# Softmax masks of a decoder trunk: from an added mask matmul to a minimum on VectorE

**Trace summary.** One profiled execution on the slowest core, in us unless ns is written; L12 is line 12 of the kernel. 1 busy time (PEld: TensorE's weight loads), 2 busy tenths in 40 slices (PEclk: granted clock), 3 DMA queues, 4 the chain that ended last, 5 costly groups with the idle time before them and its releaser, 6 DMA issues.

```text
span 2782.7 us, 53609 instructions; the slowest of 8 cores (2747.6 to 2782.7 us)
## 1 busy us (share of the span) xinstructions
PE 2501.9 (90%) x16249; PEld 1428.8 (51%) x16249; DVE 1515.7 (54%) x3176; ACT 1331.4 (48%) x3322; POOL 846.9 (30%) x1292
## 2 busy tenths in 40 slices
PE   2678897999999989999999999989898889999898
PEld 1345554565555545555555555545454445555454
DVE  0334444555655567555666554555465445567556
ACT  1555454555556533455555534454356555543312
POOL 2433232223334210334344302222243554420000
PEclk8799999999999999999999999999999889999999
DMA  9628787669677988589979762263225322245622
GB/s 143 104 95 137 154 191 190 167 166 194 149 152 134 196 191 244 158 195 183 178 156 189 191 222 72 99 185 138 91 100 170 119 84 77 57 122 167 200 98 95
DMA packets 268468, 414.15 MB, mean 149 GB/s; under 512 B 73264, under 2 KB 189152, under 8 KB 258400
## 3 DMA queue, kind: packets, MB, share of 16 engines
q1 hardware_dynamic: 170160, 334.44, 37.1%
q0 software_dynamic: 98032, 76.29, 22.9%
HBM read 396.65 MB, written 143.65 MB: 194 GB/s over the span
## 4 chain that ended last, share of the span: by engine, by line
PE 66%; DMA 10%; ACT 8%; issue 6%; DVE 5%; POOL 3%; SPq 1%; ACTq 0%; DVEq 0%; POOLq 0%
PE MB L1192 17%; PE MB L1200 17%; PE FB L972 13%; PE BB L1105 5%; DMA w_in_sb<-w_in 2%; PE FB L993 1%; PE FB L1017 1%; PE FB L1019 1%; DMA w_ub<-wu 1%; DMA wu<-w_up 1%; PE BB L977 1%; PE FB L1024 1%; POOL ft L1834 1%; ACT uT L1445 1%; DMA w_db<-wd 1%
## 5 line engine op out<-in xcount | busy, mean ns | idle before, releaser
L1192 PE MATMUL MB<-hTm,wu 128*128 128x384 bf16 (+4 forms) x4608 | 713.6, 300 | 53.2 <-DMA wu<-w_up 17.9
L1200 PE MATMUL MB<-wd,uT 128*128 128x512 bf16 (+1 forms) x2880 | 731.2, 383 | 21.6 <-DVE xacc L1684 10.1
L972 PE MATMUL FB<-w_in_sb,hT 128*128 128x512 bf16 (+1 forms) x2504 | 569.5, 372 | 53.5 <-DMA w_in_sb<-w_in 42.4
L1684 DVE SCALAR_TENSOR_TENSOR xacc<-MB,r2t,xacc 128x512 f32<-128x512 f32 (+1 forms) x720 | 531.5, 745 | 145.3 <-PE MB L1200 133.9
L1677 DVE TENSOR_TENSOR uT<-uT 128x384 bf16<-128x384 bf16 (+4 forms) x576 | 262.8, 458 | 611.0 <-ACT uT L1445 608.8
L1192 PEld LDWEIGHTS MB<-hTm,wu 128*128 128x128 bf16 x4608 | 423.7, 99 | 284.6 <-issue 79.8
L1445 ACT ACTIVATE uT<-MB 128x384 bf16<-128x384 f32 (+4 forms) x576 | 244.7, 427 | 518.8 <-PE MB L1192 516.8
L1200 PEld LDWEIGHTS MB<-wd,uT 128*128 128x128 bf16 (+1 forms) x2880 | 268.9, 100 | 289.6 <-issue 49.3
L972 PEld LDWEIGHTS FB<-w_in_sb,hT 128*128 128x128 bf16 x2504 | 244.2, 100 | 306.9 <-issue 83.3
L1225 ACT ACTIVATE ft<-FB,sstat 128x512 f32<-128x512 f32 x135 | 92.7, 687 | 244.0 <-PE FB L972 237.1
L1105 PE MATMUL BB<-w_o_sb,tq 128*128 128x512 bf16 x720 | 176.7, 391 | 3.2 <-ACT tq L1370 2.9
(11 more groups left out here) (210 smaller groups left out, 3467.8 us busy)
## 6 DMA issues: line engine op xcount, KB each, us to landing
wu<-w_ub SPq DMA_DIRECT2D x128, 512.0 KB, 5.1
wd<-w_db SPq DMA_DIRECT2D x64, 1024.0 KB, 6.8
X<-x SPq DMA_DIRECT2D x53, 512.0 KB, 5.4
xp<-X SPq DMA_DIRECT2D x45, 512.0 KB, 4.9
xacc<-xp SPq DMA_DIRECT2D x43, 512.0 KB, 5.9
x<-xacc SPq DMA_DIRECT2D x32, 512.0 KB, 5.5
w_ub<-w_up POOLq DMA_DIRECT2D x32, 512.0 KB, 16.7
w_db<-w_dn POOLq DMA_DIRECT2D x16, 1024.0 KB, 27.1
```

The lines of the kernel that those rows point to most:

```text
L972: ins = e.matmul(FB[fb % 2][:, 0:c1 - c0], lhsT=hT[:, kc, :], rhs=w_in_sb[:, kc, c0:c1], start=(kc == 0), stop=(kc == 7))
L1192: ins = e.matmul(MB[m % 3][:, 0:ntok], lhsT=wu[:, kc, f0:f0 + 128], rhs=hTm[:, kc, s['c0']:s['c0'] + ntok], start=(kc == 0), stop=(kc == 7))
L1200: ins = e.matmul(MB[m % 3][0:np_, :], lhsT=uT[s['ui']][:, fc, s['off']:s['off'] + np_], rhs=wd[:, fc, half * 512:(half + 1) * 512], start= ...
L1684: e.scalar_tensor_tensor(out=xh, in0=MB[m % 3][0:np_, :], scalar=r2t[0:np_, t['g']:t['g'] + 1], in1=xh, op0=ALU.mult, op1=ALU.add).then_in ...
```

**Old kernel.**

| | before |
|---|---|
| time, median of 3 runs | 2776.61 us (2773.87 to 2812.44) |
| profiled execution: time / span of its slowest core | 2783.8 / 2782.7 us |
| TensorE matmuls busy | 2501.9 us (90%), x16249 |
| VectorE busy | 1515.7 us (54%), x3176 |
| ScalarE busy | 1331.4 us (48%) |
| GpSimd busy | 846.9 us (30%) |
| chain that ended last | PE 66%, DMA 10%, ACT 8%, issue 6%, DVE 5%, POOL 3% |

**Reference program.**

```
scores = einsum('bnqkgd,bnskd->bnkgqs', qg, kb) * HEAD_DIM ** -0.5
dist = q_idx[:, :, None] - key_idx[:, None, :]
allowed = (dist >= 0) & (dist <= WINDOW) & (key_idx[:, None, :] >= WINDOW - n_prefix_valid)
scores = where(allowed, scores, -inf)
m = maximum(max(scores), sink)
p = exp(scores - m)
denom = sum(p) + exp(sink - m)
out = einsum('bnkgqs,bnskd->bnqkgd', p / denom, vb)
```

**Patch.** The score matmul now ends its accumulation alone. The exponential runs on unmasked scores, and VectorE then takes the minimum of the exponentials and a table that holds 2^127 where a pair is allowed and 0 where it is not. `PV` waits for that minimum. The numbers that set the order of steps are replaced too (the table `PACE`, of which 14 entries change and 2 are added, is left out here).

```diff
-LAG = 9
+LAG = 8
...
-FRONTS = {'KE': 1, 'H2S': 1, 'OTA': 1, 'SC': 1, 'SU': 0, 'OO': 1, 'AT': 1, 'OTH': 1, 'QE': 0, 'PV': 0, 'OW': 1}
+FRONTS = {'KE': 1, 'H2S': 0, 'OTA': 1, 'SC': 1, 'SU': 0, 'OO': 0, 'AT': 1, 'OTH': 2, 'QE': 0, 'PV': 0, 'OW': 1}
...
-XEARLY = 5
+XEARLY = 3
...
-CAST_RATE = (0, 1, 2, 2, 2, 1, 3, 3, 0)
+CAST_RATE = (0, 0, 2, 0, 2, 0, 1, 2, 0)
...
-    rate_part = {0: 0.585, 1: 0.638, 3: 0.688, 4: 0.462}
-    rate_k, rate_s, rate_f = 1.009, 1.769, 2.061
+    rate_part = {0: 0.585, 1: 0.638, 3: 0.495, 4: 0.456}
+    rate_k, rate_s, rate_f = 0.971, 1.663, 2.028
...
-                    e.matmul(BB[psi][:], lhsT=kT[kp][g][:], rhs=qT[t['par']][:], start=True, stop=False)
-                    e.matmul(BB[psi][:], lhsT=identb[:], rhs=bc(negm[:, s['mk'], :], 1, [128, 4, 128]), start=False, stop=True).then_inc(bb_full.h, bb_full.up((psi, s['u'])))
+                    e.matmul(BB[psi][:], lhsT=kT[kp][g][:], rhs=qT[t['par']][:], start=True, stop=True).then_inc(bb_full.h, bb_full.up((psi, s['u'])))
                 elif kd_ == 'PV':
                     psi, kp, bi, nb = s['psi'], s['kp'], s['bi'], s['nb']
-                    en.wait_ge(bb_done[psi], s['u'])
+                    en.wait_ge(capped, s['n'])
...
+                elif kd_ == 'SC':
+                    psi = s['psi']
+                    en.wait_ge(bb_done[psi], s['u'])
+                    e.tensor_tensor(out=pT[psi][:], in0=pT[psi][:], in1=bc(cap[:, s['mk'], :], 1, [128, 4, 128]), op=ALU.min).then_inc(capped.h, capped.up(s['n']))
...
-    ncur = np.where(s <= t, 0.0, -30000.0).astype(np.float32)
-    nprev = np.where(s >= t, 0.0, -30000.0).astype(np.float32)
-    c['c_negm'] = np.stack([ncur, nprev, np.full((128, 128), -30000.0, np.float32) if role == 0 else nprev], axis=1).astype(np.float32)
+    cur = np.where(s <= t, 2.0 ** 127, 0.0).astype(np.float32)
+    prev = np.where(s >= t, 2.0 ** 127, 0.0).astype(np.float32)
+    c['c_cap'] = np.stack([cur, prev, np.zeros((128, 128), np.float32) if role == 0 else prev], axis=1).astype(np.float32)
```

More of the change, by code:

```diff
@@ L29 @@
 LEAD = 3
-FRONTS = {'KE': 1, 'H2S': 1, 'OTA': 1, 'SC': 1, 'SU': 0, 'OO': 1, 'AT': 1, 'OTH': 1, 'QE': 0, 'PV': 0, 'OW': 1}
-PACE = {'P5': 1.4, 'P0': 1.09, 'NONE': 0.37, 'KP4': 0.71, 'SJ3': 0.85, 'SPV': 1.61, 'OO': 0.6, 'KLN': 1.74, 'KT': 1.15, 'SQK': 0.76, 'AT': 1.12, 'SJ1': 1.01, 'P3': 1.02, 'BG': 0.73, 'P1': 1.07, 'KM': 0.53, 'P2': 1.04, 'SEND': 1.39, 'KP3': 1.64, 'SA': 0.21, 'KSTATS': 0.43, 'H2S': 0.95, 'OTA': 1.17, 'KU': 0.87, 'CUM': 0.91}
-XEARLY = 5
+FRONTS = {'KE': 1, 'H2S': 0, 'OTA': 1, 'SC': 1, 'SU': 0, 'OO': 0, 'AT': 1, 'OTH': 2, 'QE': 0, 'PV': 0, 'OW': 1}
+PACE = {'P5': 1.4, 'P0': 0.87, 'NONE': 0.37, 'KP4': 1.19, 'SJ3': 0.87, 'SPV': 1.61, 'OO': 0.6, 'KLN': 1.72, 'KT': 1.15, 'SQK': 1.89, 'AT': 1.12, 'SJ1': 1.01, 'P3': 1.02, 'BG': 0.73, 'P1': 1.07, 'KM': 0, 'P2': 0.96, 'SEND': 1.41, 'KP3': 0.96, 'SA': 0, 'KSTATS': 0.67, 'H2S': 0.94, 'OTA': 1.17, 'KU': 0.48, 'CUM': 1.22, 'KE': 1.19, 'QT': 0.92}
+XEARLY = 3
 SCALE_AT, BLEND_AT = 'P5', 'BG'
 GROUPS = (3, 3, 5, 6, 5, 6, 5, 6, 6)
-CAST_RATE = (0, 1, 2, 2, 2, 1, 3, 3, 0)
+CAST_RATE = (0, 0, 2, 0, 2, 0, 1, 2, 0)
 CASTS = ([('in', 1, i) for i in range(6)] + [('o', 1, i) for i in range(2)]
@@ L757, in build_program @@
     c_sins = din("c_sins", [128, 8])
-    c_negm = din("c_negm", [128, 3, 128])
+    c_cap = din("c_cap", [128, 3, 128])
     c_mrel = din("c_mrel", [2, 128, 128])
@@ L805, in build_program @@
         role = sb("role", [128, 2])
-        negm = sb("negm", [128, 3, 128], BF16)
+        cap = sb("cap", [128, 3, 128], BF16)
         mrel = sb("mrel", [128, 2, 128]); mkd = sb("mkd", [128, 2, 128]); ma = sb("ma", [128, 2, 128], BF16)
@@ L878, in build_program @@
         bb_full, bb_done = sig('bb_full'), sigs('bb_done', 3, 1)
-        pv_part, foi_done, spv_done = sig('pv_part'), sig('foi_done'), sig('spv_done')
+        pv_part, foi_done, spv_done, capped = sig('pv_part'), sig('foi_done'), sig('spv_done'), sig('capped')
         mb_full, mb_done, usq_done = sig('mb_full', 1), sigs('mb_done', 3, 3), sig('usq_done')
@@ L1739, in pool_program @@
                     own(e.memset(EPS_AP[:], EPS))
-                    e.dma_start(out=negm[:], in_=c_negm).then_inc(cp_ld.h, cp_ld.up(None, 16))
+                    e.dma_start(out=cap[:], in_=c_cap).then_inc(cp_ld.h, cp_ld.up(None, 16))
                     e.dma_start(out=ma[:], in_=c_ma.rearrange("a p n -> p a n")).then_inc(cp_ld.h, cp_ld.up('all', 16))
```

**Effect.** Run time went up by 0.56%.

The changed kernel took 1.0056 times the time of the kernel before (95% interval 1.0031 to 1.0082): 2793.18 and 2794.25 us against 2773.87 and 2776.61 us. By this ratio it is about 15 us slower, not 32 us faster (the means of these pairs lie 18 us apart). Executions in which one die ran at a lower clock are left out of all comparisons here.

A forecast was written before the change was run, and what follows sets the result against it. TensorE was taken to bound the kernel where softmax is done. From 2777 us, minus 37 for the masks, plus 20 for the minimum, minus 15 for the new order, gave 2745 us, range 2708 to 2785 us.

The forecast's parts named there:

- The step that failed: At the softmax, with TensorE busy 90% of the span: a block costs the TensorE time it takes, not its latency.
- The price of the masks on TensorE: 170 mask matmuls removed after the score matmuls, at 0.22 us each rather than 0.38: about 37 us won.
- The minimum: 170 VectorE operations behind the exponentials, 0.5 to 0.7 us each: 15 to 25 us more TensorE waiting, 20 in the sum.
- one block with 1.7 us of slack: Between one exponential's end and its value matmul, 1.7 us: a minimum fits unless VectorE is in other work.
- this exception: At the softmax block: the minimum does not fit the slack if VectorE is in the middle of other work; no size given.
- The new order: New step order and later, thinner weight casts: 10 to 20 us won from waits for weights and normalised output, 15 in the sum.
- The strongest way to the other side: In-order VectorE: a waiting minimum delays MLP evictions, TensorE loses 0.5 us per block, 85 us, giving 2825 us; no separate chance.

**Why the prediction was wrong.**

The main cause of the outcome: moving the masks to VectorE puts a link between the exponential and the values' matmul, and hiding that link took an order of work that makes TensorE wait elsewhere. With all numbers of the order left as they were, the move alone made the kernel 36 us slower (1.0129 times the time before). The new order alone, masks still on TensorE, made it 23 us slower (1.0084). Together they are 15 us slower (1.0056): in the new order the minimum makes the values' matmul wait less, and more of the freed TensorE time comes back.

**The step that failed** is the first one, that a softmax block is paid as the TensorE time it takes and not as its latency. On it rest the 37 us to be won, and the low price of the minimum's latency, 20 us; both were read from the kernel in its old order. There the move lost 36 us instead of winning 17: leaving the masks out with nothing in their place gave 6 us, and the minimum then took 42. With the new order on top (20 us won, 15 forecast) that is 2777 - 6 + 42 - 20 = 2793 us, the time measured.

The terms also depend on each other, which a sum of fixed prices leaves out. Taken the other way round, the new order first loses 23 us; taking the mask work off TensorE, with the minimum kept on VectorE but outside the chain, then wins 28 (1.0084 to 0.9983); making the minimum a link of the chain loses 20 (to 1.0056).

- **The price of the masks on TensorE** (37 us, by the distance between two matmuls rather than the length of one). The busy time fell by 38.4 us. How much of it comes back depends on the order: 28 us in the new one, 6 us in the old one. With 35 us of work gone there, TensorE idled 25 us more, above all before the values' matmul, which waited 63 instead of 50 us. A busy share of 90% did not mean that the next microsecond taken away is won.
- **The minimum** (20 us net, through waits behind the exponential). In the new order it cost 20 us, and the same 170 minima beside the chain cost nothing. That the size came out is in part luck: it was worked out from the waits of the old order, where the link costs 1.0129 - 0.9978 = 1.5%, 42 us, and where the values' matmul waited 102 us in all. The argument from one block with 1.7 us of slack did not carry to that order. In the new order it nearly did: in the slowest core no minimum of ordinary length that began as soon as its exponential had ended made TensorE wait. Of the 16 waits, 9 (12.5 us) came behind a minimum that took over 1 us beside a GpSimd operation, and 7 (10.3 us) behind one that stood after other work in VectorE's program when its exponential ended; one of these waits took 7.5 us. (In the old order minima of ordinary length behind the exponential alone made up 6 of 39 such waits, 5.7 of 52.4 us.) The prediction names this exception ("unless VectorE is in the middle of other work") and gives it no price.
- **The new order** (a gain of 15 us, on the waits for weights and for the normalised output). With the minimum in place it brings 1.0129 down to 1.0056, 20 us, near the forecast, but as the difference of two larger amounts. It cut the waits at the values' matmul, for the minimum and for the output that clears its bank, from 102 to 34 us. The waits for weights did not fall with the new order alone, masks still on TensorE: 39.9 to 38.8 us for w_in and 15.6 to 20.8 for w_up (means over the cores). Its costs elsewhere were put at nothing: with the new order alone, TensorE's waits for the MLP's input rose from 11.9 to 27.4 us, for GpSimd's kd from 8.0 to 21.6, for VectorE's KC from 13.5 to 24.8 and for tq from 1.5 to 12.4, 51 us in these four (kd, KC and tq belong to the recurrence).
- **The strongest way to the other side** (VectorE held up by a minimum that waits, which delays the MLP's evictions). It didn't happen: VectorE did idle 51.9 us for exponentials, but the waits of TensorE for the MLP's evictions (xacc) are the same with and without the minimum, 11.7 and 11.6 us before an up-projection. The new order has them with matmul masks, too (10.4 against 3.3 us in the old one). What did happen is the reverse: VectorE's other work held up the minimum, 10.3 us of waits in the slowest core.

That the waits for kd come from the smaller PACE numbers of the state-only tiles (a step that makes its input is followed at once by the one that uses it) is argued from the code; the runs show only that, with the new numbers tried in two halves, these waits come with the half that holds PACE of those tiles (21.1 us against 6.0 with the other half). Which single number of the order costs what stays open, and no run puts the minimum beside the chain in the old order.

**What to carry to other kernels.**

Work taken off the busiest engine is won only where that engine doesn't then stand before a chain: look at the waits of the same stage, and leave the work out once to see the most that can be gained (here 6 of 37 us in the old order). A replacement on another engine is to be judged by whether it is a link in a chain, not by its busy time: 170 operations, 77 us of VectorE work, cost nothing beside the chain and 20 to 42 us in it, where the chain also takes over every wait and slow spell of VectorE. New numbers of an emission order are a change of their own with costs in stages that the change never names: time each change alone and both together, since their effects need not add (here 36 and 23 us slower alone, 15 together).

**What the hardware showed beside this.**

The minimum takes 0.42 us, but 20 of the 170 in the slowest core took over 1 us (19 about 1.1 us, one 1.51), each beside a GpSimd operation on two SBUF tiles that had started before it, and all 20 ended about 0.28 us after that operation. In one block of the timeline the GpSimd operation ended at 719.04 + 1.27 = 720.31 and the minimum, begun at 719.49, at 720.60. Followed through the whole timeline of that core, 9 of the 16 waits of the values' matmul for a minimum, 12.5 of 22.8 us, came behind one of these long ones. No run took the GpSimd operation away, so what it is worth in time is open. (With the minima beside the chain they start at other moments, and only 3 of 170 were drawn out beyond 0.8 us.) The Trainium skill, "SBUF — State Buffer", section "SBUF: two separate sides", says that VectorE with two SBUF inputs and GpSimd share a port pair that the first to start holds for its whole instruction; this trace agrees, with 1.11 us in place of 0.42, and with no minimum of the 20 ending before the GpSimd operation did.

Where the waits were longer, TensorE's clock was lower, too. With the minimum in the old order the mean granted clock was 0.957 of full speed on both dies, against 0.966 and 0.965 without any mask in the same order, and the same matmuls were busy for 2475.0 instead of 2459.2 us: 16 us of matmul time on top of 36 us more idle time. One place shows it happen: in the changed kernel TensorE stood still from 2203.4 to 2210.9 us, the wait of 7.5 us; the granted clock was 1.00 from 2196 to 2206.5, 0.50 (1.2 GHz) from 2206.7 to 2216.7, and 1.00 again from 2217. No run separates the clock's part of the loss from that of the waits.
